# Retention heads: partner rows of the rotary embedding swapped by DMAs of 32 partitions instead of a TensorE product

### Which function is being tuned?

```python
def axial_rope(t, rows, cols):
    half = t.shape[-1] // 2
    n = half // 2
    inv = ROPE_BASE ** (-jnp.arange(n, dtype=jnp.float32) / n)

    def rot(u, p):
        ang = p[:, None] * inv[None, :]
        cos = jnp.cos(ang)[None, :, None, :].astype(u.dtype)
        sin = jnp.sin(ang)[None, :, None, :].astype(u.dtype)
        u1, u2 = u[..., :n], u[..., n:]
        return jnp.concatenate([u1 * cos - u2 * sin, u1 * sin + u2 * cos], axis=-1)

    return jnp.concatenate([rot(t[..., :half], rows), rot(t[..., half:], cols)], axis=-1)
...
    if rope is not None:
        rq = axial_rope(rq, rope[0], rope[1])
        rk = axial_rope(rk, rope[0], rope[1])
```

### What was edited?

The matrix `perm` goes out of the constants, and with it the product on TensorE and the copy on ScalarE for heads 4 to 7. In their place the SyncE queue issues, for each of these heads, four DMAs from `rqk` into the factor buffer, each of 32 partitions and 2 KB in a partition. Those for head i are issued right behind the load that takes the slot of gate tile i-1, once the values of head i-2 are done. VectorE waits for these DMAs instead of the copy. Some semaphores of other DMAs are joined.

```diff
 SyncE
                 load(t)
+                for i in range(HEADS, 2 * HEADS):
+                    if t >= RING and FREED[t - RING] == ("sum", NO[f"gate{i - 1}"] + 1):
+
+                        sp.wait_ge(sum_taken, NO["rq.3"] + 1)
+                        sp.wait_ge(values, i - 1)
+                        for q in range(4):
+                            own, other = 32 * q, 32 * (q ^ 1)
+                            sp.dma_start(fac[i % 2][own:own + 32, 0:512],
+                                         rqk[other:other + 32, i - HEADS, :, :].rearrange("p a t -> p (a t)")
+                                         ).then_inc(partner_in[i % 2], 16)
 ScalarE
-            def turned(i):
-
-                act.wait_ge(values, i - 1)
-                copy(f"fac{i}", fac[i % 2][:, 0:512].rearrange("p (a b) -> p a b", a=2))
-
...
-                elif i < 7:
-                    turned(i + 1)
 TensorE
             def before_factors(i):
                 b = fresh(f"fac{i}")
-                if i < HEADS:
...
-                else:
-                    mm = pe.matmul(b[:, :], C("perm"), rqk[:, i - HEADS, :, :], start=True, stop=True)
...
+                if i + 1 < HEADS:
+                    before_factors(i + 1)
                 if i < 7:
-                    before_factors(i + 1)
                     token_rows(f"gate{i + 1}", tile(), hl)
 VectorE, ret_factors
-                dve.wait_ge(qdec_in, 16)
+                dve.wait_ge(later_in, 32)
...
-                dve.wait_ge(sum_taken, NO[f"fac{i}"] + 1)
+                dve.wait_ge(partner_in[i % 2], 64 * (h // 2 + 1))
 joined semaphores
-            dve.wait_ge(bias_in, 16)
+            dve.wait_ge(behind_heads_in, 32)
...
-            dve.wait_ge(reload_in, 16)
-            dve.wait_ge(rows_in, 16)
+            dve.wait_ge(behind_heads_in, 32)
+            dve.wait_ge(later_in, 32)
```

More of the change, by code:

```diff
@@ L50, in const_layout @@
 def const_layout():
-    sizes = [("ident", P), ("perm", P), ("upper", P), ("ones", P), ("lower", P), ("after", P),
+    sizes = [("ident", P), ("upper", P), ("ones", P), ("lower", P), ("after", P),
              ("before", P), ("decay", HEADS * 2 * L), ("qdec", 2 * HEADS * L), ("kdec", 16),
@@ L73, in constants @@
     put("ident", np.eye(P))
[L74 to L77, removed]
     put("upper", (i[:, None] <= i[None, :]) * 1.0)
@@ L201, in plan @@
     for i in range(7):
-        sums.append(f"fac{i + 1}")
+        if i + 1 < HEADS:
+            sums.append(f"fac{i + 1}")
         tile(f"gate{i + 1}")
@@ L495, in program @@
         cv_in, cols_in, small_in = sem("cv_in"), sem("cols_in"), sem("small_in")
-        rows_in, reload_in, bias_in, nfin_in = sem("rows_in"), sem("reload_in"), sem("bias_in"), sem("nfin_in")
+        behind_heads_in, nfin_in = sem("behind_heads_in"), sem("nfin_in")
         sum_ready, sum_taken = sem("sum_ready"), sem("sum_taken")
@@ L501, in program @@
         own_in, r_ready = sem("own_in"), sem("r_ready")
-        sc_ready, ada_step, qdec_in = sem("sc_ready"), sem("ada_step"), sem("qdec_in")
+        sc_ready, ada_step, later_in = sem("sc_ready"), sem("ada_step"), sem("later_in")
+        partner_in = [sem("partner_in0"), sem("partner_in1")]
         squares, means, roots, normed = sem("squares"), sem("means"), sem("roots"), sem("normed")
@@ L717, in _ @@
             pool.wait_ge(sum_ready, NO["mod2"] + 1)
-            pool.dma_start(C("qdec"), cdram[:, where["qdec"][0]:where["kdec"][0]]).then_inc(qdec_in, 16)
-            pool.dma_start(rows[:, :], rowdram.partition_broadcast(P)).then_inc(rows_in, 16)
+            pool.dma_start(C("qdec"), cdram[:, where["qdec"][0]:where["kdec"][0]]).then_inc(later_in, 16)
+            pool.dma_start(rows[:, :], rowdram.partition_broadcast(P)).then_inc(later_in, 16)
             pool.wait_ge(sum_ready, NO["fac3"] + 1)
@@ L723, in _ @@
             pool.wait_ge(values, 8)
-            pool.dma_start(hlat, x.rearrange("b (i p) d -> p (b i) d", p=P)).then_inc(reload_in, 16)
-            pool.dma_start(region(V, 2048), biasdram[0:2048].partition_broadcast(P)).then_inc(bias_in, 16)
+            pool.dma_start(hlat, x.rearrange("b (i p) d -> p (b i) d", p=P)).then_inc(behind_heads_in, 16)
+            pool.dma_start(region(V, 2048), biasdram[0:2048].partition_broadcast(P)).then_inc(behind_heads_in, 16)
             pool.wait_ge(y_done, 2)
-            pool.wait_ge(rows_in, 16)
+            pool.wait_ge(later_in, 32)
             c2, s2, n2 = (C(name).rearrange("p (i e) -> p i e", i=NT) for name in ("cos2", "sin2", "nsin2"))
@@ L1673, in before_factors @@
                 b = fresh(f"fac{i}")
-                if i < HEADS:
[L1675 to L1679, removed]
-                else:
-                    mm = pe.matmul(b[:, :], C("perm"), rqk[:, i - HEADS, :, :], start=True, stop=True)
+                c = slice(128 * i, 128 * i + 128)
+                pe.matmul(b[:, 0:256], la[:, 2, 0, c], cum[:, 0:256], start=True, stop=False)
+                pe.matmul(b[:, 128:256], la[:, 3, 0, c], cum[:, 0:128], start=False, stop=True)
+                pe.matmul(b[:, 256:512], la[:, 3, 1, c], cum[:, 128:384], start=True, stop=False)
+                mm = pe.matmul(b[:, 256:384], la[:, 2, 1, c], cum[:, 256:384], start=False, stop=True)
                 mm.then_inc(sum_ready, 1)
```

### What does the profiler show before the change?

One profiled execution on the slowest core, in us unless ns is written; L12 is line 12 of the kernel. 1 busy time (PEld: TensorE's weight loads), 2 busy tenths in 40 slices (PEclk: granted clock), 3 DMA queues, 4 the chain that ended last, 5 costly groups with the idle time before them and its releaser, 6 DMA issues.

```text
span 1147.2 us, 16742 instructions
## 1 busy us (share of the span) xinstructions
PE 1112.3 (97%) x6692; PEld 836.9 (73%) x6692; DVE 557.0 (49%) x1142; ACT 304.0 (26%) x707; POOL 223.5 (19%) x308
## 2 busy tenths in 40 slices
PE   7999999999999999999999999999888999999998
PEld 6779888898887888885555554477756859997443
DVE  1445344433666676532222222237885445777456
ACT  4360010026302302152111110154475242221000
POOL 0045597950680030000000000010021000000000
PEclk9999999999999999999999999999989999999999
DMA  9953333372145435568999999843400423545541
GB/s 375 398 211 111 147 147 147 147 303 74 74 157 209 184 147 188 201 253 321 425 426 426 425 425 426 361 175 108 137 15 12 178 73 118 201 155 187 180 146 38
DMA packets 35021, 241.92 MB, mean 211 GB/s; under 512 B 3979, under 2 KB 4235, under 8 KB 6525
## 3 DMA queue, kind: packets, MB, share of 16 engines
q1 hardware_dynamic: 33500, 234.46, 52.4%
q0 software_dynamic: 864, 4.16, 0.9%
q10 hardware_dynamic: 576, 2.18, 0.5%
HBM read 239.74 MB, written 1.05 MB: 210 GB/s over the span
## 4 chain that ended last, share of the span: by engine, by line
PE 89%; ACT 3%; DVE 3%; DMA 2%; SPq 1%; issue 1%; ACTq 0%; DVEq 0%
PE bank L1457 20%; PE bank L1454 11%; PE bank L1863 10%; PE bank L1434 8%; PE bank L2217 8%; PE bank L1890 5%; PE bank L1505 4%; PE bank L1820 3%; PE bank L1827 2%; DMA arena<-in_stream 2%; PE bank L1425 2%; PE bank L1666 1%; PE bank L2194 1%; PE bank L1720 1%; PE bank L1723 1%; SPq L606 1%
## 5 line engine op out<-in xcount | busy, mean ns | idle before, releaser
L1457 PE MATMUL bank<-ring,arena 128*128 128x256 f32 x784 | 174.5, 380 | 1.8 <-ACT arena L1282 0.7
L1457 PEld LDWEIGHTS bank<-ring,arena 128*128 128x128 f32 x784 | 147.9, 190 | 22.8 <-ACT arena L1282 1.0
L698 POOL TENSOR_SCALAR ring<-ring,sc,consts 128x256 f32<-128x256 f32 x128 | 93.8, 746 | 100.5 <-DMA ring<-in_stream 54.5
L885 ACT ACTIVATE arena<-bank 128x256 f32<-128x256 f32 x90 | 32.4, 381 | 194.3 <-PE bank L1457 158.8
L1434 PE MATMUL bank<-ring,arena 128*128 128x256 f32 x320 | 71.0, 380 | 0.0
L1434 PEld LDWEIGHTS bank<-ring,arena 128*128 128x128 f32 x320 | 60.3, 190 | 9.3 <-issue 0.8
L1454 PE MATMUL bank<-arena,ring 128*128 128x128 f32 x528 | 63.0, 275 | 0.0
L1454 PEld LDWEIGHTS bank<-arena,ring 128*128 128x128 f32 x528 | 61.7, 192 | 0.5
L1863 PE MATMUL bank<-ring,arena 128*64 128x256 f32 x512 | 57.0, 381 | 0.0
L1434 PE MATMUL bank<-ring,hTl 128*128 128x256 f32 x256 | 56.6, 379 | 0.0
L745 POOL TENSOR_SCALAR arena<-arena,rA 128x1024 f32<-128x1024 f32 x2 | 5.7, 2828 | 253.1 <-ACT arena L1054 253.1
(11 more groups left out here) (521 smaller groups left out, 1989.8 us busy)
## 6 DMA issues: line engine op xcount, KB each, us to landing
ring<-in_stream SPq DMA_DIRECT2D x163, 1024.0 KB, 7.3
arena<-in_stream SPq DMA_DIRECT2D x38, 1024.0 KB, 12.8
hTl<-in_stream SPq DMA_DIRECT2D x9, 1024.0 KB, 11.5
hTc<-in_stream SPq DMA_DIRECT2D x9, 1024.0 KB, 13.4
consts<-in_consts ACTq DMA_DIRECT2D x1, 1408.0 KB, 12.3
arena<-in_mem SPq DMA_DIRECT2D x2, 512.0 KB, 5.6
arena<-in_x SPq DMA_DIRECT2D x1, 1024.0 KB, 19.2
arena<-in_ctx SPq DMA_DIRECT2D x1, 1024.0 KB, 23.8
```

The lines of the kernel that those rows point to most:

```text
L698: pool.tensor_scalar(wk, wk, scv[:, k, 0:1], ones[:, 0:1], ALU.mult, ALU.mult).then_inc(ada_step, 1)
L885: ins = act.activation((p[:, 0, :], p[:, 1, :], first)[n], b, ACT.Copy)
L1457: mm = pe.matmul(b, lhs(*source, k), rhs[:, k, :], start=(start and k == 0), stop=(k == 3), skip_group_check=True)
```

### How long did it take before?

| | before |
|---|---|
| median of three runs | 1147.2 us (1145.43 to 1151.67) |
| span of the profiled execution | 1147.2 us |
| TensorE busy (PE) | 1112.3 us, 97% |
| VectorE busy (DVE) | 557.0 us, 49% |
| ScalarE busy (ACT) | 304.0 us, 26% |
| GpSimd busy (POOL) | 223.5 us, 19% |
| read from HBM | 239.74 MB, 210 GB/s over the span |
| chain that ended last | PE 89%, ACT 3%, DVE 3%, DMA 2%, SP queue 1% |

### What happened to the run time?

The kernel now needs 0.88% more time.

| | before | after |
|---|---|---|
| median | 1148.19 us (six runs, 1145.43 to 1151.67) | 1158.16 us (six runs, 1156.05 to 1159.24) |
| ratio, 95% interval | 1 | 1.0088 (1.0073 to 1.0104) |
| span of the profiled execution | 1147.2 us | 1156.9 us |
| TensorE busy | 1112.3 us | 1110.1 us |
| VectorE busy | 557.0 us | 556.0 us |

The kernel became 0.9% slower, although TensorE and ScalarE do less. The two traces run alike up to the scores of head 3 (305.5 us before, 305.4 after). The branch products behind the heads, which stand in the chain at 368.31 us before, stand there at 378.21 after: 9.9 us later. From there to the end both take the same 778.9 and 778.7 us. So the whole difference arises between these two points, and nearly all of the loss at head 4.

A forecast was written before the change was run, and what follows sets the result against it. TensorE was taken to bound the eight heads. Head 4's 10.7 us slip less 2.6 us of products (8.1 net), up to 1.7 at head 5, against about 1 from GpSimd, gave about +9: 1156.0 us, range 1151.5 to 1161.0.

The forecast's parts named there:

- TensorE bounds the heads, and four swapping products of 0.86 us go: Heads 4 to 7: TensorE alone is the chain of waits from head 3 on; removing four swapping products takes out 3.4 us.
- The queue is held by GpSimd: SyncE's queue at head 4: swapping DMAs stand behind loads, one waiting for GpSimd's modulation tile, finished at 317.5 us.
- The time of head 4's scores: TensorE at head 4: rows land at 325 us, factors come at 329 instead of scores at 318.35, about 10.7 us later.
- about 1 us against its sum: GpSimd's modulation tiles: they may end about 1 us sooner while VectorE idles.
- The two loads: SyncE's queue ahead of head 4's DMAs: two 1 MB loads, 6.0 us to landing, fill it to about 323.5 us.
- VectorE's five products: VectorE at head 4, after the partner rows land: five products take 4.1 us and give factors at 329 us.
- Up to 1.7 us more at head 5: Head 5: rows behind the next GpSimd tile (330.3 us) give 342 us against 340.3, up to 1.7 us more.
- The forecast of +9: Whole kernel: the sum of the predicted terms, about 9 us slower; slower by over 0.5% had chance 0.90.
- The way to the other side: Head 4: rows land before scores are due, the queue passing GpSimd's tile earlier; only 3.4 us of products remain, 1143.8 us.

### Why was the prediction right?

The prediction was 1156.0 us with a range of 1151.5 to 1161.0; the kernel took 1158.16 us, 0.88% more than before (interval 0.73 to 1.04%). The main cause is the order of SyncE's queue: the DMAs that swap the partner rows of head 4 stand behind a weight load that waits for a GpSimd tile, and TensorE stood still for 11.5 us at the scores of head 4, in one single wait. The prediction had this mechanism. That its times came out so close is in part luck: several terms were off and cancel.

- **TensorE bounds the heads, and four swapping products of 0.86 us go.** Right. Moved ahead of the weight loads, so that the rows were always there in time, the same DMAs made the kernel 0.29% faster than before (1144.70 against 1148.53 us, interval 0.13 to 0.44%), and its trace shows 3.45 us less over heads 3 to 7, four times 0.86.
- **The queue is held by GpSimd.** Right. With GpSimd's tiles shortened, the second ended 3.4 us sooner, the DMAs went out 3.4 us sooner and the stall fell from 11.5 to 7.9 us. With head 4 alone put back on TensorE, the stall moved to head 5, behind the next GpSimd tile (12.0 us; the kernel took 1161.06 us). With the DMAs two loads further up in the queue, ahead of the load that waits for GpSimd, the loss was gone: 1148.68 us, ratio 1.0000 (0.9981 to 1.0018).
- **The time of head 4's scores.** Forecast 329 us, measured 328.88, but by terms that cancel. GpSimd ended its tile at 315.9 us and not at 317.5: VectorE, standing still, no longer slowed it (the eight products of a tile took 4.29 us instead of 5.70); the prediction had set only about 1 us against its sum for this. The two loads were mis-sized: they were given 6.0 us from the tile's end to landing, and the second landed 8.5 us behind it. The 6.0 was a median over loads issued first and second of a pair; in the kernel before, the seconds took 6.8 to 7.3 us and not 6.0. The rows then landed 0.7 us behind the second load and not 1.5, and VectorE's five products took 3.6 us and not 4.1. The four issues, 2 us from first to last, were not in the sum; the first DMA, issued 2 us ahead of the last, landed only 1.1 us ahead of it.
- **Up to 1.7 us more at head 5.** The forecast had head 5's rows late as well, behind the next GpSimd tile. That did not come. GpSimd's third tile ended at 325.8 us instead of 330.3, so head 5's factors were ready at 340.9 us, and TensorE came to its scores at 342.05.
- **A term that was missing.** The granted clock fell to 0.50 in the stall, and the scores of head 4 and the gate tile behind it took 9.71 us instead of 7.77: 1.9 us. With it the sum closes: 10.5 us for head 4's scores, 1.9 for the clock, less three products of 0.86, is 9.9 us, and the branch products behind the heads begin 9.9 us later. The forecast of +9 came near without this term because it held the 1.7 us of head 5 in its place. Of the 2.2 us between 1156.0 and 1158.16, 1.0 is the base: the forecast was laid on 1147.2 us, and the kernel before took 1148.19 in the median of six runs.
- **The way to the other side.** The prediction gave 1143.8 us for rows that land in time because the queue gets past GpSimd's tile. The time was near, 1144.70 us with the DMAs ahead of the loads: the same change, with another place for the sixteen DMAs in the program. The condition was not enough: ahead of the load that waits for that tile, but behind two others, the DMAs gave 1148.68 us.

What the prediction did not see is what the weight loads that move at the same time do to the rows. Issued from ScalarE's queue, with no weight tile ahead of them in it, the DMAs still took a median of 6.7 us and up to 9.3 us to land, against 2.0 us with no load under way; TensorE waited at all four retention heads (4.6 us in all) and the kernel took 1151.66 us, 0.31% more than before (interval 0.16 to 0.47%). By that, two causes have to be kept apart: the order of the queue cost about 10 us, and the weight traffic that moves at the same time another 4 us or more (1148.68 and 1151.66 against 1144.70 us), as much as the change can gain. Whether the small DMAs' data or only their completion waits for the large ones was not told apart here.

### What carries over to other kernels?

A DMA on the path of the busiest engine inherits every wait that stands ahead of it in its queue, so read off which engine frees the tile of the load before it, and when, ahead of costing the transfer itself. Then look at what else moves at that time: here the four DMAs of a head, 256 KB, had all landed 3.8 to 4.3 us after the first was issued when they went ahead of the loads, and 8 to 11 us after it when they went just behind two loads of 1 MB or, from ScalarE's queue, beside two or three. What helped here was to issue the small DMAs just ahead of the large ones, not behind or beside them. And add what the clock takes back when the stall is over, 1.9 us here.

### What did the runs show of the hardware?

- A DMA of 64 KB from SBUF to SBUF landed in 1.9 to 2.5 us when no weight load was under way, and in 5.9 to 7.3 us with two loads of 1 MB just ahead of it in its queue. Each took about 0.6 us to issue, a load of 1 MB mostly 0.3 to 0.4 us.
- The cost goes both ways: the second of two loads issued together landed 6.8 to 7.0 us after its issue with nothing behind it (three pairs of the kernel before), and 8.2 to 9.1 us with four such DMAs behind it (three pairs after the change).
- One GpSimd product on 128 x 256 elements took 0.55 us, and 1.0 to 1.5 us beside a VectorE product with both inputs in SBUF. So the eight of a tile took 4.29 us with VectorE waiting or reading one input from PSUM, 5.70 us with two of the eight beside such products, and 7.56 us with five. The Trainium skill, SBUF — State Buffer, section "Who interferes with whom", says that a VectorE instruction with two inputs in SBUF contends with a GpSimd instruction that reads SBUF; the 1.0 to 1.5 against 0.55 us agrees.
- An eighth of the columns took GpSimd 2.76 us instead of 4.29 for the same eight products.
- After 11.5 us without work TensorE was granted 0.50 of its clock, and after 7.9 us as well (with GpSimd's tiles shortened); behind the 11.5 us the first 9.7 us of work would have taken 7.8 us before.
